# Low halves of weight slabs on the vector engine, in a hybrid HGRN2 and retention layer

**Profiler page.** How to read it: one execution, slowest core, us unless ns; L and a number is a source line. 1 busy time by engine, 2 the same in 40 slices (tenths; PEclk the granted TensorE clock), 3 DMA queues, 4 the chain that set the end, 5 groups by cost and what they waited for, 6 DMA issues and landing times. The chain is left out here.

```text
span 1855.5 us, 22101 instructions
## 1 busy us (share of the span) xinstructions
PE 1671.6 (90%) x7747; PEld 1314.7 (71%) x7747; DVE 895.9 (48%) x1333; ACT 662.5 (36%) x913; POOL 663.6 (36%) x345
## 2 busy tenths in 40 slices
PE   6689989988988998898998899897999799999997
PEld 1577767677676776776767777674787588888885
DVE  1476287277357537618735754764345533333002
ACT  4435423343342442433334334242233422322113
POOL 1434225224233432522423343340344244444441
PEclk9899989999999998999999999998999899999999
DMA  8122122122211212212121222120332233333221
GB/s 312 50 57 80 46 69 71 54 63 62 68 45 57 79 57 62 74 45 71 54 68 56 67 58 68 57 79 23 113 101 80 68 91 91 101 91 99 94 90 68
DMA packets 212667, 140.82 MB, mean 76 GB/s; under 512 B 4641, under 2 KB 197793, under 8 KB 212641
## 3 DMA queue, kind: packets, MB, share of 16 engines
q1 hardware_dynamic: 212640, 140.47, 25.3%
HBM read 138.36 MB, written 2.10 MB: 76 GB/s over the span
## 5 line engine op out<-in xcount | busy, mean ns | idle before, releaser
L251 POOL TENSOR_TENSOR wlo<-raw,whi 128x1024 fp32r<-128x1024 f32 x202 | 502.8, 2489 | 1100.9 <-ACT whi L247 1100.9
L257 PE MATMUL bank<-hx_hi,whi 128*128 128x512 f32 x1184 | 496.9, 420 | 50.2 <-DVE acc_b L885 29.6
L258 PE MATMUL bank<-hx_lo,whi 128*128 128x512 f32 x1184 | 475.4, 402 | 0.0
L259 PE MATMUL bank<-hx_hi,wlo 128*128 128x512 f32 x1184 | 474.5, 401 | 0.0
L247 ACT ACTIVATE whi<-raw 128x1024 fp32r<-128x1024 f32 x202 | 213.3, 1056 | 308.1 <-PE bank L259 287.1
L257 PEld LDWEIGHTS bank<-hx_hi,whi 128*128 128x128 f32 x1184 | 230.7, 195 | 113.0 <-issue 58.6
L259 PEld LDWEIGHTS bank<-hx_hi,wlo 128*128 128x128 f32 x1184 | 230.6, 195 | 51.3
L258 PEld LDWEIGHTS bank<-hx_lo,whi 128*128 128x128 f32 x1184 | 231.6, 196 | 49.4 <-issue 5.0
L257 PE MATMUL bank<-hc_hi,whi 128*128 128x256 f32 x384 | 116.5, 303 | 30.0 <-DVE modt L896 30.0
L810 ACT ACTIVATE E<-E 128x1024 f32<-128x1024 f32 x56 | 59.3, 1059 | 218.0 <-DVE E L932 217.9
L258 PE MATMUL bank<-hc_lo,whi 128*128 128x256 f32 x384 | 115.4, 300 | 0.0
(11 more groups left out here) (266 smaller groups left out, 2589.8 us busy)
## 6 DMA issues: line engine op xcount, KB each, us to landing
raw<-in_w_in_dram SPq DMA_DIRECT2D x104, 512.0 KB, 3.9
mraw<-in_w_mod_dram SPq DMA_DIRECT2D x32, 512.0 KB, 4.0
raw<-in_w_ffn_gate_dram SPq DMA_DIRECT2D x22, 512.0 KB, 3.8
raw<-in_w_ffn_up_dram SPq DMA_DIRECT2D x22, 512.0 KB, 3.8
raw<-in_w_ffn_down_dram SPq DMA_DIRECT2D x22, 512.0 KB, 3.3
wm<-in_w_mod_dram SPq DMA_DIRECT2D x4, 2048.0 KB, 8.5
raw<-in_w_proj_ret_dram SPq DMA_DIRECT2D x16, 512.0 KB, 3.7
xt<-in_x_dram SPq DMA_DIRECT2D x2, 2048.0 KB, 12.9
```

What stands on the lines that cost most here:

```text
L251: pool.tensor_tensor(wlo[slot][:, :], raw[slot][:, :], whi[slot][:, :].bitcast(F32), ALU.subtract).then_inc(lo_done, 1)
L257: pe.matmul(dst, whi[slot][:, cols], pick(pair[0]), start=start, stop=False)
L258: pe.matmul(dst, whi[slot][:, cols], pick(pair[1]), start=False, stop=False)
L259: return pe.matmul(dst, wlo[slot][:, cols], pick(pair[0]), start=False, stop=stop)
```

**Starting point.**

| | before |
|---|---|
| median of 3 runs | 1856.88 us (1856.56 to 1857.29) |
| profiled execution, first to last instruction | 1855.5 us |
| mean granted TensorE clock | 0.953 |
| TensorE busy | 1671.6 us, 90% |
| VectorE busy | 895.9 us, 48% |
| ScalarE busy | 662.5 us, 36% |
| GpSimd busy | 663.6 us, 36% |
| low halves on GpSimd | 202, mean 2489 ns |
| high halves on ScalarE | 202, mean 1056 ns |
| traffic | 140.8 MB, mean 76 GB/s |

**Task.**

```python
mod_x = (jnp.matmul(jax.nn.silu(c), w_mod[l]) + b_mod[l])[:, None, :]
sh1, sc1, g1, sh2, sc2, g2 = jnp.split(mod_x, 6, axis=-1)
hx = _modulate(_rmsnorm(x, norm1_w[l]), sh1, sc1)
px = _mixer_inputs(hx, w_in[l], lb_f_all[l], lb_b_all[l], rope)   # one projection, split by heads
x_mix = _mix(px, s_hf, s_hb, s_rf, s_rb, log_g_f, log_g_b, *branch_w)
x = x + g1 * x_mix.astype(x.dtype)
hx2 = _modulate(_rmsnorm(x, norm2_w[l]), sh2, sc2)
x = x + g2 * _swiglu(hx2, w_ffn_gate[l], w_ffn_up[l], w_ffn_down[l])
return _rmsnorm(x, final_norm_w)
```

**Modification.**

- GpSimd has no work behind the prologue. The low halves of the heads are made by VectorE, at steps of their own in the table, `lo.X`, which make the low half of the slab after next behind slab `X`. In the tail they stand in VectorE's loops.
- The modulation sums go to VectorE. A load now brings two blocks of rows by 512 columns (`mraw`), and step `mv m` adds them, scaled by `silu_c`, onto `macc`. After `mv3` one step `mod` makes four one-column products into one bank, and one copy goes into `modt`.
- The order of a head's steps is new.

```diff
+MODC = 512
 STEPS = [
...
+    "f.a", "hstat'", "rmean'", "f.b", "f.d", "rcent'", "f.c", "f.e", "b.a", "b.b", "lo.f", "rvar'", "hgn'", "b.d", "b.c", "hp",
+    "b.e", "lns'", "lo.b", "gates", "norms'", "q.a", "q.b", "v.a", "v.b", "v.c", "q.d", "prep0", "v.d", "lo.q", "v.e", "mv0",
+    "Tv", "prep1", "rk.a", "lo.v", "mul0", "rk.b", "rk.d", "rk.c", "pa.0'", "pa.1'", "rk.e", "job0", "mul1", "pa.2'", "pa.3'",
+    "lo.rk", "prep2", "lo.pa'", "job1", "KVc", "pb0.0'", "mul2", "pb0.1'", "rv0.a", "strip", "prep3", "post1", "rv0.b", "job2",
+    "prep4", "rv0.c", "mul3", "post2", "lo.pb0'", "job3", "rv0.d", "rv0.e", "lo.rv0", "prep5", "pb1.0'", "mul4", "pb1.1'",
+    "lo.pb1'", "Trv0", "rg0.a", "rg0.b", "post3", "job4", "rg0.d", "prep6", "mul5", "post4", "rv1.a", "mv1", "job5", "rv1.b",
+    "rv1.d", "prep7", "mul6", "rv1.c", "post5", "rv1.e", "lo.rg0", "job6", "rq.a", "mul7", "job7", "mul8", "rq.b", "post6",
+    "lo.rv1", "prep9", "rg1.a", "mv2", "post7", "rq.d", "job8", "lo.rq", "prep10", "Trv1", "rg1.b", "mul9", "post8", "job9",
+    "prep11", "mul10", "rg1.d", "rkT", "mul11", "lo.rg1", "g.a", "job10", "g.b", "KVf", "rKV", "mv3", "g.d", "att0", "KVb",
+    "lo.g", "att1", "av0", "att2", "av1", "att3", "av2", "av3", "mod", "hgo", "rstate",
 ]
...
-                                    sp.dma_start(mraw[:, :, :], wmod[:, :, bass.ds(tile * P, P)]).then_inc(mraw_in, 16)
+                                    sp.dma_start(mraw[:, :, :], wmod[:, 2 * m:2 * m + 2, bass.ds(i * MODC + 16 * P, MODC)]).then_inc(mraw_in, 16)
...
-                    @block.gpsimd
-                    def _(pool):
-                        def work(i, phase):
-                            for name, n in slabs[phase].items():
-                                if phase != "first" or n >= 2:
-                                    split_lo(pool, i * NSLAB + n, n % 2)
...
+                                elif name == "mod":
+                                    after(pe, mraw_used, of(h, 4, 4))
+                                    wait_free(pe, "mod.ctx", h)
+                                    for j in range(4):
+                                        m = pe.matmul(at("mod.ctx")[:, j:j + 1], macc[:, j * P:(j + 1) * P], ones[:, 0:1], start=True, stop=True)
+                                    m.then_inc(full[bank_of["mod.ctx"]], 1)
...
+                                elif name == "lo":
+                                    s = slabs[phase][part] + 2
+                                    split_lo(dve, pass_n * NSLAB + s, s % 2)
+                                elif name[:2] == "mv":
+                                    m_ = int(name[2:])
+                                    dve.drain()
+                                    dve.wait_ge(mraw_in, of(h, 64, 16 * m_ + 16))
+                                    for k in range(2):
+                                        col = silu_c[:, 2 * m_ + k:2 * m_ + k + 1]
+                                        if m_ == 0 and k == 0:
+                                            dve.tensor_scalar(macc[:, :], mraw[:, 0, :], col, None, ALU.mult)
+                                        else:
+                                            if k:
+                                                dve.drain()
+                                            m = dve.scalar_tensor_tensor(out=macc[:, :], in0=mraw[:, k, :], scalar=col, in1=macc[:, :],
+                                                                         op0=ALU.mult, op1=ALU.add)
+                                    m.then_inc(mraw_used, 1)
...
                 with dve.Fori(0, FT // 2) as i:
                     for t in range(2):
                         n = i * 2 + t
+                        for slot in range(2):
+                            split_lo(dve, i * 4 + (SF + 2 + 2 * t + slot), slot)
                         after(dve, free[2 * t], i + 5)
```

More of the change, by code:

```diff
@@ L59 @@
 MOD_AFTER = {"q": 0, "rg0": 1, "rq": 2, "g": 3}
+MODC = 512
 STEPS = [
-    "f.a", "hstat'", "rmean'", "f.b", "rcent'", "f.d", "f.c", "f.e", "rvar'",
-    "b.a", "b.b", "b.d", "b.c", "b.e", "hgn'", "hp", "lns'", "gates", "norms'",
-    "q.a", "q.b", "q.d", "v.a", "v.b", "v.d", "v.c", "v.e", "prep0",
[8 rows of a table removed]
+    "f.a", "hstat'", "rmean'", "f.b", "f.d", "rcent'", "f.c", "f.e", "b.a", "b.b", "lo.f", "rvar'", "hgn'", "b.d", "b.c", "hp",
+    "b.e", "lns'", "lo.b", "gates", "norms'", "q.a", "q.b", "v.a", "v.b", "v.c", "q.d", "prep0", "v.d", "lo.q", "v.e", "mv0",
[8 rows of a table added]
 ]
@@ L101, in uses @@
             return [(name + ".ctx", 2)]
-        if name[:3] == "mod":
-            return [(name + ".ctx", 2)]
+        if name == "mod":
+            return [("mod.ctx", 2)]
         if name in PROJ:
@@ L247, in split_hi, with split_lo @@
             act.activation(whi[slot][:, :], raw[slot][:, :], ACT.Copy).then_inc(hi_done, 1)
[L249 to L252 removed]
+        def split_lo(eng, s, slot):
+            eng.wait_ge(hi_done, s + 1)
+            eng.tensor_tensor(wlo[slot][:, :], raw[slot][:, :], whi[slot][:, :].bitcast(F32),
+                              ALU.subtract).then_inc(lo_done, 1)
         def passes(pe, dst, slot, col, pair, pick, start, stop):
@@ L580, in _ @@
                             load_slab(sp, j, w_in[:, :, COL["ga"] + j * P:COL["ga"] + (j + 1) * P], P, H * NSLAB + j)
-                    @block.gpsimd
-                    def _(pool):
-                        def work(i, phase):
-                            for name, n in slabs[phase].items():
-                                if phase != "first" or n >= 2:
-                                    split_lo(pool, i * NSLAB + n, n % 2)
-                                if name in MOD_AFTER:
-                                    pool.wait_ge(mraw_in, i * 64 + (16 * MOD_AFTER[name] + 16))
-                                    pool.tensor_tensor(mraw[:, :, :], mraw[:, :, :], silu_c[:, 0:KT].unsqueeze(2).to_broadcast([P, KT, P]), ALU.mult)
-                                    for k in (4, 2, 1):
-                                        pool.drain()
-                                        m = pool.tensor_tensor(mraw[:, 0:k, :], mraw[:, 0:k, :], mraw[:, k:2 * k, :], ALU.add)
-                                    m.then_inc(mraw_summed, 1)
-                        over_heads(pool, work)
-                        for slot in range(2):
-                            split_lo(pool, H * NSLAB + slot, slot)
                     @block.tensor
@@ L645, in head @@
                                     gemm(h, name, part)
-                                elif name.startswith("mod"):
-                                    m_ = int(name[3:])
-                                    pe.wait_ge(mraw_summed, of(h, 4, m_ + 1))
-                                    wait_free(pe, name + ".ctx", h)
-                                    pe.matmul(at(name + ".ctx")[:, 0:1], mraw[:, 0, :], ones[:, 0:1], start=True, stop=True)\
-                                        .then_inc(full[bank_of[name + ".ctx"]], 1)
+                                elif name == "mod":
[4 more added lines that the diff above has]
+                                    m.then_inc(full[bank_of["mod.ctx"]], 1)
                                 elif name in ("Tv", "Trv0", "Trv1"):
@@ L1120, in _ @@
                 sp.wait_ge(y_stored, 16 * 2 * NT)
-            @block.gpsimd
-            def _(pool):
-                with pool.Fori(0, (SD + FT - S0 - 2) // 2) as i:
-                    for slot in range(2):
-                        split_lo(pool, i * 2 + (S0 + 2 + slot), slot)
             @block.tensor
@@ L1300, in _ @@
                         dve.tensor_tensor(one(g[1], n), nu[t][:, :], one(g[0], n).bitcast(F32), ALU.subtract).then_inc(g_done, 1)
+                with dve.Fori(0, FT // 2 - 1) as i:
+                    for slot in range(2):
+                        split_lo(dve, i * 2 + (SD + 2 + slot), slot)
                 for n in range(KT):
```

24 lines of the change are left out of this document (11 added, 13 removed), and 8 rows, old and new, of the table STEPS.

**Outcome.**

| | before | after |
|---|---|---|
| median | 1857.09 us (1856.56 to 1859.07) | 1774.22 us (1772.56 to 1774.67) |
| profiled execution, span | 1855.5 us | 1772.6 us |
| mean granted TensorE clock | 0.953 | 0.971 |

What follows compares the result with a forecast made beforehand. TensorE, 90% busy, was taken to bound the kernel with its waits and half-clock stretches. Seven passes -59, first pass -10, tail 0 make -69 us from 1856.9: forecast 1787 us, range 1755 to 1825.

Steps and rivals of the forecast that it cites:

- The low half's price: A 128x1024 low-half subtraction on VectorE was put at 1.13 us, 14 of them a pass, between bounds of 0.6 and 2.39.
- The rival of full durations: VectorE operations don't overlap at their ends: 22 added ones cost 1.8 us a pass, 1800 us in all; chance 12%.
- Where TensorE waits: At `rk.a`, TensorE waits 5.5 us for `lo.q` behind gates and norms, plus 3.0 us lost at the half clock.
- The small stalls: Short TensorE waits in a pass at `pa.3'`, `pb0.1'`, `pb1.0'`, `job5` and `att1`: 4.3 us together, too short for the clock.
- the prediction's signs: What traces would show if right, among them scans 144 to 145 us apart and one `rk` wait of 5 to 6.
- What was said to go: Waits at `job2` (2.3), for `pb1`'s accumulations (3.9) and `kTf` (1.9), with 5.1 us of half clock, and `modt`'s stop.
- The sum: Seven passes at 8.4 us less give -59, the first pass -10, the tail 0: -69 us in all.
- the tail: Behind the passes: gains and added low halves nearly cancel, -0.1 us, about 0, with 5 us to either side.
- the block end: The last block of the passes ends with a low half, 2.4 us on GpSimd, 1.1 on VectorE: 1.2 us earlier.
- No waits left: Rival: TensorE bounds all passes without waits, 1703 us; chance 7%; the chain gates, norms, `lo.q` spoke against it.
- The stalls only move: Rival: half of the 8.4 us a pass returns as small waits and one more clock fall, 1822 us; chance 10%.
- Slower: Rival: TensorE waits for nearly every low half, since VectorE's levels outlast its work: +12 us a pass, 1941 us; 6%.

**Why the prediction was right.**

**The low half's price**, 1.13 us, taken by length between 0.6 and 2.39. It lasts 1222 ns, and where the next operation stands right behind it (110 times) the median from start to start is 1.136 us. The Trainium skill's rule on the drain would have made it 1.22; the same section says further that a next operation that isn't held back starts earlier, and the trace agrees with that. The rival of full durations (1800 us) falls.

**Where TensorE waits.** Foreseen at `rk.a`: 5.5 us behind `norms'` and `lo.q`; measured 5.64. The clock fell as foreseen, but it cost 1.85 us (3.7 us at 0.50) and not 3.0. The term was taken from the clock's fall behind the 4.2 us wait of the earlier trace rows. The clock was down as long as there, but it fell earlier in the stop. This is a size, not a mechanism.

**The small stalls**: 4.3 us foreseen. At `pa.3'` 0.82 for 1.3, at `pb0.1'` 0.34 (another 0.5 in the weight loads' wait) for 1.0, at `pb1.0'` 0.77 for 1.0, at the transposes by a job 0.46 for 0.2, at `att1` 0.66 for 0.8: 3.1 to 3.6. All are in the places named, and only that at the transposes is longer. Together with 5.64 and 1.85 that is some 11 us where 12.8 stood in the forecast: 142.9 - 10.8 = 132.1 us clean, for 131.8. So the period is 143, a little under the 144 to 145 of the prediction's signs.

**What was said to go** did: no wait for `modt`, none at `job2`, none over 0.6 us for `pb1`'s accumulations or `kTf`, and no half clock behind them. The cause that was given, GpSimd's blocking, is borne out for `job2` alone: in the old order TensorE waits 2.1 to 2.2 us there in the six middle passes with GpSimd's low halves (1830 us) and under 0.5 without them (1818 us). For `pb1`'s accumulations that pair has 0.6 to 1.1 and 1.8 us, so the low halves' blocking isn't shown to be their cause; 3.9 fell to about 1 with the sums alone. The wait for `kTf` is 1.4 to 3.1 us in the one and up to 2.6 in the other.

**The sum.** A period gives 9.5 us where 8.4 stood, six are 57.1. From the last scans to TensorE's last matmul on `y` it is 155.2 us for 162.2, so the seven passes gave 64 for 59. The first interval of the scans (94.72 to 213.92) gives 11.6 for 10. 0.4 us lie ahead of the first scans. From the last matmul on `y` to the end it is 6.8 us shorter, where 0 was forecast (after, then before):

```profile
1228.10:1772.60 544.50, 519.67 (x2242) 420.80 (x2242) 206.75 (x249) 163.19 (x188) 0.00 (x0) 0.98 0.30 93
```
```profile
1304.20:1855.50 551.30, 524.61 (x2242) 419.77 (x2242) 173.00 (x160) 163.09 (x188) 217.97 (x89) 0.98 0.30 91
```

Together that is the 82.9 by which both spans and medians differ. (The prediction's own sum, 1856.9 - 69, is 1788; it wrote 1787.)

The step that failed in size is the tail. The prediction had "TensorE is full in the FFN" and put nothing there for the kernel before; its terms only set a low half ahead of each VectorE result against the blocking that goes. But TensorE's weight loads waited 0.5 us for a low half of GpSimd in each of the 11 turns of the FFN's loop, and in four places of the gate products. In the FFN that was 4.2 us, and with the tail on GpSimd again it is back. The waits that were priced came about nearly so: the last `mrg` chain 2.32 us for 1.65 (+0.7 for +0.5), the down projection's first bank 0.91 for 1.1, the sum of squares 3.0 for 4.1 (-1.1 for -0.5). At the block end 1.2 us were foreseen, and the wait was 3.02 for 4.24; the stretch behind it had a better clock, which wasn't in the sum. The seven us behind that wait, after and before:

```profile
1231.00:1238.00 7.00, 6.91 (x23) 5.59 (x24) 0.65 (x2) 0.00 (x0) 0.00 (x0) 0.76 0.85 313
```
```profile
1308.00:1315.00 7.00, 6.63 (x17) 5.26 (x18) 0.84 (x3) 0.00 (x0) 0.00 (x0) 0.56 0.83 306
```

(0.76 - 0.56) x 7 = 1.4 us. These two, 2.6 us together, stay in the run with the tail on GpSimd, which has 548.8 us for 551.3; the other 4.2 are the low halves'.

**What the rivals were worth.** No waits left (1703): its chain stood in the way as argued, and with the chain loosened in three steps the time is 1738. The stalls only move (1822): half of the gain of a pass was to come back, and the pass gained more than forecast. Slower (1941): a loss of this size is real, in the old order with `lo` behind each slab, 1982 us, but by another mechanism than the rival's. There VectorE's work wasn't too long: it stood waiting for high halves with work for TensorE behind it. The prediction gave the rival 6% for this table, which the runs neither support nor deny, but its argument against it, that VectorE has the time, was the weaker half: the run of 1982 has the same load on VectorE. What decides is where the engine that takes its steps in order stands waiting, and what stands behind.

**Where the gain is from.** The prediction put it down to blocked time that goes, some 15 us a pass, and to `mod` stops. Both bear out: 25 to 27 us by the sums and one `mod`, 36 by the low halves. The rows of VectorE in the pass of the earlier trace rows last 17.5 us longer in all than the same shapes do in the changed kernel, for the 15 that were put. The prediction didn't price the new order by itself; that was 20 us. The blocking is worth even more where the order has VectorE on the path (78 us). These shares hold along the path that was walked, since the parts aren't independent.

**What to carry to other kernels.**

Work on an idle engine isn't free if its reads hold up the engine on the path: compare the same shape's mean between groups, and look for rows that end just behind a row of the other engine. When moving work with a wait onto an engine that takes its steps in order, the place can decide more than the length: put it where what it waits for is surely there, and ahead of what TensorE waits for longest. When a wait is left, read backwards on the engine that ends it and take out what doesn't belong there (here 14 us); of two moves within the chain one gave 18 us, by putting ahead what TensorE awaits first, and the other nothing. And small waits that come back in every turn of a loop add up: 0.38 us in 11 turns were more than any single wait of the tail that changed.

**What the runs showed that was not expected.**

- GpSimd operations of 2.3 us that nobody waits for, 110 of them, made the kernel 78 us slower; at half the length 29 us; with writes only, at 324.5 us busy, 2.5 us.
- The blocking goes both ways: the 128x992 subtraction lasts 1.84 us when it is first and up to 2.88 us when VectorE is.
- A VectorE subtraction of 128x1024 float32 lasts 1.222 us, and what stands right behind it starts 1.136 us after its start: 0.09 us before it ends, as with 128x256 (0.34 and 0.42).
- After a stop of 5.64 us the granted clock was 0.50 for 3.7 us, and then 1.00; after one of 4.24 us it was 0.51 over 6.2 us. The clock was down some 6.8 us in both, but with the longer stop some 3.2 of them lay in the stop, for 0.8. The loss didn't grow with the stop.
- In the kernel before, TensorE was 90% busy and looked full in the FFN, and still lost 0.38 us in each turn of that loop to a low half that came late.
